# Both residual norms taken on whole rows with a matrix of ones, ScalarE logarithm and exponential, and one Newton step

**Trace summary.** The page is one execution under the profiler, slowest core; times in us unless marked ns, Lnnn a source line. Parts: engine busy times, 40 slices in busy tenths (PEclk is TensorE's granted clock), DMA queues, the critical chain, the costliest instruction groups (busy, mean ns, idle before and its releaser), DMA issues.

```text
span 871.9 us, 13632 instructions
## 1 busy us (share of the span) xinstructions
PE 863.8 (99%) x5348; PEld 780.4 (90%) x5348; DVE 674.2 (77%) x849; ACT 443.3 (51%) x671; POOL 93.9 (11%) x104
## 2 busy tenths in 40 slices
PE   9999999999999999999999999999999999999997
PEld 7998889999999999988888888899999999988885
DVE  6689879998677679655656475998888888789977
ACT  6765544665453444522444342555544555467555
POOL 0111111111112110024200063000000000000001
PEclk9999999999999999999999999999999999999999
DMA  9978879788999992642222022223223332367622
GB/s 346 404 269 270 209 167 284 245 248 227 306 245 249 261 219 76 250 185 97 71 75 85 13 97 96 97 80 114 96 96 101 124 112 84 139 217 236 195 95 97
DMA packets 29183, 149.90 MB, mean 172 GB/s; under 512 B 3072, under 2 KB 3200, under 8 KB 17408
## 3 DMA queue, kind: packets, MB, share of 16 engines
q1 hardware_dynamic: 19312, 108.67, 34.8%
q0 software_dynamic: 8944, 35.65, 18.0%
q10 hardware_dynamic: 880, 4.92, 1.5%
HBM read 145.04 MB, written 38.27 MB: 210 GB/s over the span
## 4 chain that ended last, share of the span: by engine, by line
PE 93%; DVE 3%; ACT 1%; DMA 1%; issue 1%; POOL 0%; SPq 0%; POOLq 0%; DVEq 0%; ACTq 0%
PE psum L1914 30%; PE psum L1915 30%; PE psum L1916 30%; DMA pack<-first 1%; ACT blk L574 1%; PE psum L1948 0%; PE psum L2346 0%; PE psum L2219 0%; DVE blk L1195 0%; DVE psum L1856 0%; DVE fol L1195 0%; PE psum L1961 0%; PE psum L1964 0%; PE psum L1967 0%; DVE outb L1901 0%
## 5 line engine op out<-in xcount | busy, mean ns | idle before, releaser
L1914 PE MATMUL psum<-th,w7h 128*128 128x256 f32 x504 | 142.8, 283 | 0.0
L1916 PE MATMUL psum<-th,w7l 128*128 128x256 f32 x504 | 142.6, 283 | 0.0
L1915 PE MATMUL psum<-tl,w7h 128*128 128x256 f32 x504 | 142.6, 283 | 0.0
L1195 DVE TENSOR_TENSOR wl<-raw,wh 128x2048 fp32r<-128x2048 f32 (+1 forms) x40 | 75.7, 1910 | 34.7 <-ACT wh L574 34.7
L1914 PEld LDWEIGHTS psum<-th,w7h 128*128 128x128 f32 x504 | 96.7, 192 | 0.1
L1915 PEld LDWEIGHTS psum<-tl,w7h 128*128 128x128 f32 x504 | 96.7, 192 | 0.0
L1916 PEld LDWEIGHTS psum<-th,w7l 128*128 128x128 f32 x504 | 96.7, 192 | 0.0
L1914 PE MATMUL psum<-gth,blk 128*128 128x256 f32 x256 | 72.6, 283 | 0.2 <-ACT gsnap L574 0.2
L1915 PE MATMUL psum<-gtl,blk 128*128 128x256 f32 x256 | 72.4, 283 | 0.0
L574 ACT ACTIVATE wh<-raw 128x2048 fp32r<-128x2048 f32 (+1 forms) x40 | 61.9, 1567 | 20.2 <-PE psum L1916 13.2
L574 ACT ACTIVATE blk<-raw 128x1024 fp32r<-128x1024 f32 (+1 forms) x38 | 46.4, 1235 | 48.4 <-PE psum L1916 25.9
(11 more groups left out here) (321 smaller groups left out, 2386.4 us busy)
## 6 DMA issues: line engine op xcount, KB each, us to landing
raw<-weights SPq DMA_DIRECT2D x60, 1024.0 KB, 4.8
fo_sums<-fo POOLq DMA_DIRECT2D x10, 1024.0 KB, 7.1
fo_sums<-fo POOLq DMA_DIRECT2D x10, 768.0 KB, 10.9
sums<-w_sums SPq DMA_DIRECT2D x5, 1024.0 KB, 6.5
fo_sums<-fo_sums POOLq DMA_DIRECT2D x10, 512.0 KB, 13.9
raw<-fo_sums SPq DMA_DIRECT2D x10, 512.0 KB, 4.7
more<-fo_sums SPq DMA_DIRECT2D x10, 512.0 KB, 4.8
raw<-weights SPq DMA_DIRECT2D x5, 768.0 KB, 5.7
```

What stands on the lines that cost most here:

```text
L1195: return V.tensor_tensor(dst, v, f32(hi), ALU.subtract)
L1914: nc.tensor.matmul(dst, lh, rh, start=start, stop=False, **kw)
L1915: nc.tensor.matmul(dst, lh, rl, start=False, stop=False, **kw)
L1916: return nc.tensor.matmul(dst, ll, rh, start=False, stop=stop, **kw)
```

**Timings so far.**

| What | Value |
| --- | --- |
| time, median of 3 runs | 873.75 us (873.53 to 874.3) |
| time of the profiled execution, and its span | 873.69 us, 871.9 us |
| PE busy | 863.8 us (99%) |
| DVE, ACT, POOL busy | 674.2 us (77%), 443.3 us (51%), 93.9 us (11%) |
| granted TensorE clock | 0.998 of full speed |
| PE, 415 to 545 us | busy throughout |
| `L1942`, sum into columns, both sites | 16 instructions |
| `L1948`, spread, both sites (of 32 in the kernel) | 16 instructions |
| `L472`, inverse root on POOL | 3.02 us at the first site, 3.00 at the second |
| `L574`, ACT copy of 128x512 from PSUM (`qh`) | 0.60 us |
| `L1602`, DVE product of 128x512 (`rstd_q`) | 0.69 us |
| `L1638`, DVE copy of the spread root, 128x512 | 0.69 us |
| `rstd_q` ready, first `q` scaling ends, first `score` may begin | 426.98, 428.3, about 437 us |
| `rstd_f` ready, last `hn` tile ends | 539.19, 548.8 us |

**Computes.**

```python
def rmsnorm(x, g):
    xf = x.astype(jnp.float32)
    y = xf * lax.rsqrt(jnp.mean(xf * xf, axis=-1, keepdims=True) + EPS)
    return (y * g.astype(jnp.float32)).astype(x.dtype)
...
x = x + merged @ w_o                       # 512 tokens x 1024 channels
...
q = (rmsnorm(x, g_xattn) @ w_xq)           # first residual norm
... attention over 256 memory tokens, 4 heads ...
x = x + o @ w_xo
...
gate, up = jnp.split(rmsnorm(x, g_ffn) @ w_ffn_in, 2, axis=-1)   # second residual norm
x = x + (jax.nn.silu(gate) * up) @ w_ffn_out
```

**Modification.** At both sites, ScalarE rounds `acc2` to fp32r (`acc_h`) and GpSimd forms the rest (`acc_l`). TensorE multiplies a 128 x 128 matrix of ones with each of the two, 512 columns, and accumulates both in bank 4, so that each partition holds the sum of every token. ScalarE takes Ln of the mean plus EPS, then Exp of minus a half of it, and stores the mean; VectorE makes one Newton step in three operations on 128 x 512. The four-column sums, the roots on GpSimd, the spreads and the copies of bank 4 are gone. At the first site the TensorE step moves from between the two tiles of query panel 0 to behind the first k of the second tile; at the second site from k = 6 of the first tile (sum) and k = 4 of the second (spread) to behind the first k of the second. The low half of the values is formed after the Newton step instead of before it. Some semaphores of the stores and loads of keys and values are merged.

```diff
             sum_squares(x2_ready, res_acc)
-            pool.wait_ge(var_ready, 7)
-            rsqrt(small(QR, TT), small(QV, TT), TT).then_inc(rstd_ready, 1)
+            squares_low(0)
+            pool.wait_ge(acc_parts, 2)
             sum_squares(x3_ready, res_acc)
-            pool.wait_ge(var_ready, 8)
-            rsqrt(small(GR, TT), small(GV, TT), TT).then_inc(rstd_ready, 1)
+            squares_low(1)
...
+            def squares_low(site):
+                pool.wait_ge(acc_parts, 2 * site + 1)
+                nc.gpsimd.tensor_tensor(acc_l[:], acc2[:], acc_h[:].bitcast(F32), ALU.subtract).then_inc(acc_parts, 1)
...
+            def squares_high(site):
+                act.wait_ge(res_acc, site + 1)
+                copy(acc_h[:], acc2[:]).then_inc(acc_parts, 1)
+
+            def root_estimate(site, row):
+                act.wait_ge(res_sums, site + 1)
+                nc.scalar.activation(root[:], bank[4][:], ACT.Ln, bias=eps[:], scale=1.0 / D).then_inc(root_steps, 1)
+                act.wait_ge(root_steps, 3 * site + 1)
+                nc.scalar.activation(row[:], root[:], ACT.Exp, scale=-0.5).then_inc(root_steps, 1)
+                nc.scalar.activation(mean[:], bank[4][:], ACT.Identity, bias=eps[:], scale=1.0 / D).then_inc(root_steps, 1)
...
             split_hi(Q0 + 1)
-            act.wait_ge(kv_back, 32)
+            squares_high(0)
+            act.wait_ge(kv_moved, 64)
             copy(kh[:], keys_again[:]).then_inc(kv_hi, 1)
+            root_estimate(0, rstd_q)
             copy(vh[:], values[:]).then_inc(kv_hi, 1)
...
             split_hi(FI0 + 1)
+            squares_high(1)
+            root_estimate(1, rstd_f)
...
+            def inverse_root(site, row):
+                dve.wait_ge(root_steps, 3 * site + 2)
+                chain(V.tensor_tensor(root[:], row[:], row[:], ALU.mult))
+                dve.wait_ge(root_steps, 3 * site + 3)
+                chain(V.scalar_tensor_tensor(out=root[:], in0=root[:], scalar=-0.5, in1=mean[:], op0=ALU.mult, op1=ALU.mult))
+                V.scalar_tensor_tensor(out=row[:], in0=root[:], scalar=1.5, in1=row[:], op0=ALU.add, op1=ALU.mult).then_inc(row_ready, 1)
+                dve.wait_ge(row_ready, site + 1)
...
             split_lo(Q0 + 1)
-            dve.wait_ge(res_sums, 1)
-            V.tensor_scalar(small(QV, TT), bank[4][:, 0:TT], 1.0 / D, EPS, ALU.mult, ALU.add).then_inc(var_ready, 1)
-            for part, whole, high, low in ((0, keys_again, kh, kl), (1, values, vh, vl)):
-                dve.wait_ge(kv_hi, part + 1)
-                lo(low[:], whole[:], high[:]).then_inc(kv_lo, 1)
-            dve.wait_ge(spread_done, 3)
-            V.tensor_copy(rstd_q[:], bank[4][:]).then_inc(res_spread_read, 1)
-            dve.wait_ge(res_spread_read, 1)
+            dve.wait_ge(kv_hi, 1)
+            lo(kl[:], keys_again[:], kh[:]).then_inc(kv_lo, 1)
+            inverse_root(0, rstd_q)
+            dve.wait_ge(kv_hi, 2)
+            lo(vl[:], values[:], vh[:]).then_inc(kv_lo, 1)
...
-            dve.wait_ge(res_sums, 2)
-            V.tensor_scalar(small(GV, TT), bank[4][:, 0:TT], 1.0 / D, EPS, ALU.mult, ALU.add).then_inc(var_ready, 1)
             split_lo(FI0 + 1)
-            dve.wait_ge(spread_done, 4)
-            V.tensor_copy(rstd_f[:], bank[4][:]).then_inc(res_spread_read, 1)
-            dve.wait_ge(res_spread_read, 2)
+            inverse_root(1, rstd_f)
...
-            def sum_columns(dst, acc, tiles):
-
-                for t in range(tiles):
-                    ins = nc.tensor.matmul(dst[:, t:t + 1], acc[:, t * P:(t + 1) * P], ones[:, 0:1], start=True, stop=True)
-                return ins
-
...
+            def sum_everywhere(site):
+
+                pe.wait_ge(acc_parts, 2 * site + 2)
+                nc.tensor.matmul(bank[4][:], ones_r[:], acc_h[:], start=True, stop=False)
+                nc.tensor.matmul(bank[4][:], ones_r[:], acc_l[:], start=False, stop=True).then_inc(res_sums, 1)
...
+            def sum_x2():
+                pe.wait_ge(high_read, 4 + 20 + 1)
+                sum_everywhere(0)
...
-                    ins = fm_tile(bank[2 * (h % 2) + t][:], n % SLOTS, t, h_hi, h_lo, ready=(hl_ready, KT))
+                    ins = fm_tile(bank[2 * (h % 2) + t][:], n % SLOTS, t, h_hi, h_lo, ready=(hl_ready, KT),
+                                  between=(1, sum_x2) if h == 0 and t == 1 else None)
                     ins.then_inc(first_tile if t == 0 else panel_done, 1)
-                    if h == 0 and t == 0:
-                        pe.wait_ge(res_acc, 1)
-                        pe.wait_ge(high_read, 4 + 20 + 1)
-                        sum_columns(bank[4], acc2, TT).then_inc(res_sums, 1)
-                    if h == 0 and t == 1:
-                        pe.wait_ge(rstd_ready, 7)
-                        spread(bank[4], QR, TT).then_inc(spread_done, 1)
...
             def sum_x3():
-                pe.wait_ge(res_acc, 2)
                 pe.wait_ge(exp_ready, TT * HEADS)
-                sum_columns(bank[4], acc2, TT).then_inc(res_sums, 1)
-
-            def spread_x3():
-                pe.wait_ge(rstd_ready, 8)
-                spread(bank[4], GR, TT).then_inc(spread_done, 1)
+                sum_everywhere(1)
...
-                                  between=((6, sum_x3), (4, spread_x3))[t] if i == 0 else None)
+                                  between=(1, sum_x3) if i == 0 and t == 1 else None)
```

More of the change, by code:

```diff
@@ L210, in build @@
     cst = at("cst", 206.25, [1])
+    eps = at("eps", 206.375, [1])
     hd = at("hd", 206.5, [PAD])
+    ones_r = at("ones_r", 206.75, [P], F32R)
+    acc_h = at("acc_h", 194, [S], F32R)
+    acc_l = at("acc_l", 196, [S], F32R)
+    root = at("root", 194, [S])
+    mean = at("mean", 198, [S])
     RM = 0
@@ L217, in build @@
     FS, FV, FR = 44, 52, 56
-    XV, XR, QV, QR, GV, GR = 60, 64, 68, 72, 76, 80
+    XV, XR = 60, 64
     MS, XS = 84, 88
@@ L243, in build @@
         rstd_x_kept = sem("rstd_x_kept")
-        kv_back, x_back = sem("kv_back"), sem("x_back")
+        x_back = sem("x_back")
         sums_formed, gth_ready, gtl_ready = sem("sums_formed"), sem("gth_ready"), sem("gtl_ready")
@@ L280, in build @@
         value_part, value_held, value_out = sem("value_part"), sem("value_held"), sem("value_out")
-        keys_stored, values_stored = sem("keys_stored"), sem("values_stored")
+        kv_moved = sem("kv_moved")
         kv_hi, kv_lo = sem("kv_hi"), sem("kv_lo")
@@ L293, in build @@
         high_read = sem("high_read")
-        x2_ready, res_acc, res_sums, res_spread_read = (
-            sem(n) for n in ("x2_ready", "res_acc", "res_sums", "res_spread_read"))
+        x2_ready, res_acc, res_sums, root_steps, row_ready = (
+            sem(n) for n in ("x2_ready", "res_acc", "res_sums", "root_steps", "row_ready"))
+        acc_parts = sem("acc_parts")
         q_scaled, qh_ready, ql_ready = (sem(n) for n in ("q_scaled", "qh_ready", "ql_ready"))
@@ L403, in _ @@
             sp.wait_ge(v_scaled, 4)
-            sp.dma_start(kv_store[1], values[:].rearrange("p a b -> p (a b)")).then_inc(values_stored, 16)
+            sp.dma_start(kv_store[1], values[:].rearrange("p a b -> p (a b)")).then_inc(kv_moved, 16)
             sp.wait_ge(k_scaled, 4)
-            sp.dma_start(kv_store[0], keys[:].rearrange("p a b -> p (a b)")).then_inc(keys_stored, 16)
+            sp.dma_start(kv_store[0], keys[:].rearrange("p a b -> p (a b)")).then_inc(kv_moved, 16)
             sp.wait_ge(lo_ready, GC[0] + 1)
@@ L464, in _ @@
             nc.gpsimd.memset(ones[:], 1.0).then_inc(const_ready, 1)
+            nc.gpsimd.memset(eps[:], EPS)
             nc.gpsimd.memset(cst[:], -0.5).then_inc(const_ready, 1)
@@ L567, in _ @@
             for t in range(TT):
-                pool.wait_ge(var_ready, t + 9)
+                pool.wait_ge(var_ready, t + 7)
                 rsqrt(small(FR + t), small(FV + t), 1).then_inc(rstd_ready, 1)
@@ L612, in _ @@
             copy(hd[:, 0:1], cst[:])
+            copy(ones_r[:], ones[:])
             def mem_hi(k):
@@ L732, in _ @@
             split_hi_halves(A22)
-            act.wait_ge(keys_stored, 16)
+            act.wait_ge(kv_moved, 32)
             for m in range(2):
@@ L925, in _ @@
             act.dma_start(X[:], x_in).then_inc(x_back, 16)
-            act.dma_start(keys_again[:].rearrange("p a b -> p (a b)"), kv_store[0]).then_inc(kv_back, 16)
-            act.dma_start(values[:].rearrange("p a b -> p (a b)"), kv_store[1]).then_inc(kv_back, 16)
+            act.dma_start(keys_again[:].rearrange("p a b -> p (a b)"), kv_store[0]).then_inc(kv_moved, 16)
+            act.dma_start(values[:].rearrange("p a b -> p (a b)"), kv_store[1]).then_inc(kv_moved, 16)
             for i in range(4, 8):
@@ L1159, in left_out @@
             def left_out(t):
-                act.wait_ge(rstd_ready, t + 9)
+                act.wait_ge(rstd_ready, t + 7)
                 act.wait_ge(f_gained, t + 1)
@@ L1347, in _ @@
```

(6 more changed lines are left out.)

**Effect.** New time over old: 1.0013, so close to no change.

The change made the kernel slightly slower: 875.17 us median (874.09 to 876.27, 20 executions) against 873.94 us (873.53 to 875.98, 20 executions), a ratio of 1.0013 with a 95% interval of 1.0007 to 1.0019. The profiled execution has a span of 872.4 us against 871.9.

What follows compares the result with a forecast made beforehand. TensorE was taken to bound the kernel, busy without a gap from 415 to 545 us. 2.66 us saved less 0.45 less about 0.15 gave a gain of 2.05 us: 871.7 us predicted, range 870.9 to 873.3.

Steps and rivals of the forecast that it cites:

- TensorE's stream shortens by 2.66 us: Both norms: removing old sums and spreads takes 3.58 us from TensorE, four new fp32r matmuls add 0.92 us.
- Waiting for the rest of the squares costs 0.3 and 0.15 us: At the two new sums: TensorE arrives about when GpSimd's `acc_l` is ready; 0.3 us allowed first, 0.15 second.
- Slack hides the later root at the first norm: First norm: the root takes longer, but first scores come only at 437 us against a root at 426 to 427.
- At the second norm VectorE's chain moves earlier nearly as much as TensorE, so a few tenths are lost: Up to the first Strassen product, slack 0.25 us: VectorE's waits for weights move earlier too; about 0.15 us lost.
- The strongest way to the other side: Ln-to-Exp table load of 1.28 us delays `hn` and VectorE; TensorE waits over 3 us, end about 874.6 us.
- the class within 0.2%: Whole kernel: time within 0.2% of before, chance 0.31, beside 0.62 for faster and 0.07 for slower.

**Why the prediction was wrong.**

The main cause of the measured outcome is that the new sums and the second root come too late for their readers, although they take less of TensorE: TensorE stands 0.93 and 0.92 us at the two sums, and the root of the second norm reaches `hn` 1.79 us later than before, so that TensorE waits for VectorE 33 us further on. 2.66 us were forecast to leave TensorE's stream, and 2.05 to remain; 1.2 us were lost instead. Step by step:

**TensorE's stream shortens by 2.66 us: right.** With the two matmuls of ones moved to where their input is ready, they cost 0.45 us a norm against 1.79 for the old sum and spread: 2.68 us over both.

**Waiting for the rest of the squares costs 0.3 and 0.15 us: wrong, and the first failing term.** It took GpSimd's subtraction at the 1.63 us of an addition of the same size. The subtraction with its fp32r output took 2.54 and 2.53 us at the two norms, TensorE waited 0.93 and 0.92 us by the view of waits, and the matmuls with the gap cost 1.63 us at the first norm and 1.62 at the second, instead of 0.45. That is 1.18 us a norm, or 2.35 where 0.45 were allowed, and nearly the whole saving. With the subtraction alone moved to VectorE, where it took 0.69 us, the shortest span fell from 872.3 to 869.8 us, and the time to 872.81 us, just faster than before (ratio 0.9990, 0.9981 to 0.9999; shortest span 2.2 us below).

**Slack hides the later root at the first norm: right in its outcome, not in its reason.** The root was not later: it was ready at 426.28 us against 426.98. The scaling of `q` that reads it was, at 428.79 against 427.01, because the low half of the values now comes first on VectorE, and slack hid that: the first scores started at 436.94 against 437.01. With the first norm alone in the new form the kernel took 873.75 us, and no new wait shows behind its sum.

**At the second norm VectorE's chain moves earlier nearly as much as TensorE, so a few tenths are lost: wrong, and the step that decided the sign.** The prediction saw that the slack there is 0.25 us, and then reasoned about VectorE's waits for weights only, without adding up when the root arrives. It arrived 1.79 us later: later sum, a pass of logarithm and one of exponential, a table load of 1.28 us between them, and three VectorE operations of 0.69 us for the Newton step. 1.38 us of this were absorbed, nearly all in an idle stretch of VectorE of 1.30 us. The only other one near 1 us before the first Strassen product (TensorE's `th` with `w7h`, which waits for VectorE's third product `hid`), 0.91 us ahead of a later weight half, follows ScalarE work that itself waits for `hn`, and stayed at 0.91; so the last 0.41 us came through, and TensorE's own saving became a wait. With the second norm alone changed, the kernel took 874.46 us (ratio 1.0010, 1.0001 to 1.0019), and the shortest span was 0.6 us above before. With both sums moved so that TensorE never waits at them, it took 874.03 us, because the wait reappeared at the first Strassen product with 1.45 us. With the logarithm replaced as well by Identity, so that the load between the two falls away at the second norm, it took 872.58 us, 1.45 us less, and the first Strassen product started 1.27 us earlier.

**The strongest way to the other side** was a table load of 1.28 us between logarithm and exponential that makes VectorE's busy stretch late, with over 3 us of waiting and an end at 874.6 us. The load and the late stretch were there. The waits were smaller, 0.93, 0.92 and 0.34 us, and those at the sums came of GpSimd's subtraction and not of the load. This way had no chance of its own; the measured 0.13% slower lies in the class within 0.2%, which had 0.31, but 875.17 us is far above the upper bound of 873.3. That 874.6 is so near is in part luck, as 0.5 us of the loss lies in a place that no step of the prediction looked at.

**Outside the span: not foreseen.** The time beyond the span was 1.73 us (median) before, 1.71 and 1.74 in the kernels with one norm changed, and 2.23 us with both changed, 0.5 of the 1.2 us lost (medians). The program with both norms changed has 13,594 instructions by the page against 13,632, and 31 packets in the queue of instructions against 32. With both norms new and TensorE's warm-up given more but shorter matmuls, 13,626 instructions and 32 packets, the time outside the span was 1.79 us. So the norms alone don't make it. The program's length goes with it in all eight kernels; since that warm-up also ended 3.6 us later, a part of the later timing isn't excluded. In the Trainium skill, "Runtime: NRT & Kernel Launch", section "Instruction fetch mechanics", instructions are refilled in blocks of 16 KiB; the profile's 0.52 MB in 32 packets agree with that size. What such a block does at the end of an execution no run here shows; the packets are the sign, not a shown mechanism.

The account of the profiled execution: TensorE's stream is 0.15 us late at 413 us, ahead of the change (VectorE's `X`, 413.72 against 413.56, shows 0.16); 0.22 us are won at each norm, the wait for VectorE at the first Strassen product and the restart behind it cost 0.60, so that it is 0.31 late there, and 0.46 at the end. To this comes 0.5 us outside the span. What makes the delay ahead of the change was not tested; ScalarE's first copy of data starts at 5.31 instead of 5.11, behind the new copy of the matrix of ones. The medians say the same: the span grew by 0.55 us and the time outside it by 0.5. What remains of the 1.2 us is below the spread of the spans. A part of that spread goes with a wait of TensorE for a weight half at 82 to 98 us, far ahead of both norms; whether the change alters how often it comes was not tested.

**What to carry to other kernels.**

A shorter stream on the bottleneck engine pays only if its inputs and its results come as early as before: add up the new chain from the last input to the first reader, operation by operation, and compare it with the old arrival, not only the work. Look for the next tight hand-over even 30 us on, where an engine without idle time carries a delay unchanged. And price an operation by a row of the same engine, operation, size and output type; where no such row exists, say so and give the term a wide bound: here it took 2.54 us and not 1.63.

**What the runs showed of the hardware.**

- GpSimd's 128x512 subtraction with an fp32r output took 2.53 to 2.55 us, its additions with an f32 output of the same size 1.61 to 1.63 us. Whether the type or the operation makes the difference was not separated. On VectorE the same subtraction took 0.69 us.
- Logarithm followed by exponential cost ScalarE two table loads of 1.28 us at each norm. With Identity in the logarithm's place the second norm had none, and the first still had one of 1.28 us ahead of the exponential.
- The time of an execution beyond its span went with the number of instruction packets in all eight kernels: 1.7 to 1.9 us with 32, 1.8 to 2.9 with 31.
- At the start of the kernel float32 matmuls of one column took 0.21 us a record, as much as those of 128 columns (5.09 us for 24 records in the changed kernel); the same form in the middle of the kernel took 0.81 us for eight, from the start of the first to the start of the next matmul.
